# Receptance and gate input on 64 own tokens as matmul weights, with the token ahead of them summed by VectorE

**Trace summary.** The page is one execution under the profiler, slowest core; times in us unless marked ns, Lnnn a source line. Parts: engine busy times, 40 slices in busy tenths (PEclk is TensorE's granted clock), DMA queues, the critical chain, the costliest instruction groups (busy, mean ns, idle before and its releaser), DMA issues.

```text
span 844.2 us, 15120 instructions; the slowest of 8 cores (836.6 to 844.2 us)
## 1 busy us (share of the span) xinstructions
PE 724.8 (86%) x6814; PEld 448.3 (53%) x6814; DVE 255.5 (30%) x364; ACT 166.4 (20%) x271; POOL 48.8 (6%) x46
## 2 busy tenths in 40 slices
PE   4998989999999999999999999996766666666665
PEld 3888989779975555664465776432222122122111
DVE  3759677975322332113620242200000000000000
ACT  4374472021321211112200111210000000000000
POOL 0335413000000000000000000000000000000000
PEclk9999999999999999999999999999999999999999
DMA  8944444996578998899999999999999999999995
GB/s 275 340 159 150 160 152 158 290 331 241 181 235 264 314 341 299 281 341 341 342 346 338 334 342 343 344 336 337 338 346 341 330 344 341 346 324 346 344 346 187
DMA packets 34928, 250.07 MB, mean 296 GB/s; under 512 B 3952, under 2 KB 4080, under 8 KB 5040
## 3 DMA queue, kind: packets, MB, share of 16 engines
q1 hardware_dynamic: 34272, 246.14, 86.0%
q0 software_dynamic: 448, 2.88, 1.0%
q10 hardware_dynamic: 144, 0.08, 0.1%
HBM read 248.83 MB, written 0.26 MB: 295 GB/s over the span
## 4 chain that ended last, share of the span: by engine, by line
PE 58%; DMA 33%; DVE 6%; ACT 2%; issue 1%; SPq 0%; POOL 0%; DVEq 0%; ACTq 0%
PE st L467 21%; DMA ring<-in_panels 17%; PE st L439 7%; PE mb L496 7%; PE st L570 5%; DMA vT<-in_panels 4%; DMA ring<-in_out_panels 4%; DMA MTT<-in_panels 4%; DMA vecs<-in_out_panels 4%; PE st L805 3%; PE st L528 2%; PE st L529 2%; PE st L530 2%; PE st L450 2%; DVE wlo L1216 1%; PE mb L646 1%
## 5 line engine op out<-in xcount | busy, mean ns | idle before, releaser
L467 PE MATMUL st<-ring,vecs 128*64 128x512 f32 x336 | 80.5, 604 | 31.4 <-DMA ring<-in_panels 30.9
L528 PE MATMUL st<-xhi,whi 128*128 128x256 f32 x256 | 75.8, 296 | 7.9 <-DVE wlo L1216 5.7
L1541 DVE TENSOR_TENSOR chain<-st,vecs 128x256 f32<-128x256 f32 x11 | 4.7, 425 | 235.7 <-ACT vecs L1162 235.7
L529 PE MATMUL st<-xlo,whi 128*128 128x256 f32 x256 | 73.9, 289 | 0.0
L530 PE MATMUL st<-xhi,wlo 128*128 128x256 f32 x256 | 73.9, 289 | 0.0
L467 PE MATMUL st<-ring,hn 128*64 128x512 f32 x272 | 67.5, 607 | 0.0
L467 PEld LDWEIGHTS st<-ring,vecs 128*64 128x64 f32 x336 | 22.0, 136 | 79.1 <-issue 42.5
L439 PE MATMUL st<-hn,ring 128*128 128x256 f32 (+1 forms) x288 | 52.9, 346 | 11.2 <-DMA ring<-in_panels 11.2
L439 PEld LDWEIGHTS st<-hn,ring 128*128 128x128 f32 x288 | 46.2, 197 | 18.3 <-DMA ring<-in_panels 11.2
L528 PEld LDWEIGHTS st<-xhi,whi 128*128 128x128 f32 x256 | 50.4, 197 | 10.0 <-DVE wlo L1216 6.4
L876 ACT ACTIVATE by_tokens<-st,rs 128x512 f32<-128x512 f32 x23 | 15.8, 687 | 200.5 <-PE st L467 200.5
(11 more groups left out here) (328 smaller groups left out, 949.7 us busy)
## 6 DMA issues: line engine op xcount, KB each, us to landing
ring<-in_panels SPq DMA_DIRECT2D x133, 1024.0 KB, 15.4
vecs<-in_panels SPq DMA_DIRECT2D x25, 1024.0 KB, 25.5
MTT<-in_panels SPq DMA_DIRECT2D x14, 1024.0 KB, 30.8
kT<-in_panels SPq DMA_DIRECT2D x11, 1024.0 KB, 23.1
vT<-in_panels SPq DMA_DIRECT2D x11, 1024.0 KB, 22.0
hn<-in_panels SPq DMA_DIRECT2D x10, 1024.0 KB, 32.8
ring<-in_out_panels SPq DMA_DIRECT2D x7, 1024.0 KB, 34.0
gates<-in_panels SPq DMA_DIRECT2D x6, 1024.0 KB, 33.6
```

Source lines behind the costliest of these rows:

```text
L467: last = mm(b[halves[k % 2], :], tokens(k), w[:, k % KW * NC:(k % KW + 1) * NC], start=k < 2, stop=k >= kd - 2)
L528: mm(dst, w_hi, xhi[:, k, :], start=k == 0, stop=False)
L529: mm(dst, w_hi, xlo[:, k, :], start=False, stop=False)
```

**Starting point.**

| what | before |
|---|---|
| median of three runs | 845.5 us |
| profiled execution's own time | 846.32 us |
| its span (slowest core) | 844.2 us |
| PE busy | 724.8 us, 86% |
| DVE busy | 255.5 us, 30% |
| ACT busy | 166.4 us, 20% |
| HBM read | 248.83 MB, 295 GB/s over the span |
| the chain that ended last | PE 58%, DMA 33%, DVE 6%, ACT 2% |
| L570 matmuls (xg and r) | x320 records, 39.6 us |
| granted clock of the eight cores | 0.991 to 0.998 |

**Task.**

```python
hn = rms_norm(h, norm_mix[l])
proj = hn @ w_in[l]
q, k, v, p_rwkv, gates = jnp.split(proj, [...], axis=-1)
...
xs = p_rwkv + mu * (token_shift(p_rwkv) - p_rwkv)      # each token mixes with the token ahead of it
r, k, v, xw, xa, xg = jnp.split(xs, [i1, i2, i3, i4, i5], axis=-1)
...
g = jax.nn.sigmoid(xg) @ g2
...
y = wkv7_scan(r, decay, k, v, -kk, kk * ah)
bonus = jnp.sum(rh * kh * r_k, axis=-1, keepdims=True) * vh
return (y * lnx_w + lnx_b + bonus) * g
```

**Modification.** Receptance and gate input go through `narrow` and a similar `gate_lora_in`: 64 own tokens are the stationary operand, and 512 or 256 weight columns move. Their panels are loaded in another cut, with all columns of some of the feature tiles in a slot. The token ahead is computed on VectorE by `last_token`, 16 steps of 128x256 and 32 of 128x512, in which the weights times one column of hn are added up per partition; TensorE adds over the partitions in `last_sums`, and VectorE puts that column in front. A slot of these ten panels is loaded again only when TensorE and VectorE have both read it. The first eight gate panels go ahead of g2. The numbers of fill steps ahead of the small products are changed.

```diff
@@ -65,7 +65,7 @@
 ORDER = (["lw", "la"] + ["k"] * 4 + ["w2a2"] + ["k"] * 4 + ["v"] * 8 + ["ak"] * 2 + ["av"] * 2
-         + ["aq"] * 8 + ["xg"] * 2 + ["r"] * 8 + ["g2"] + ["gates"] * 32 + ["att_o"] * 8 + ["rwkv_o"] * 8
+         + ["aq"] * 8 + ["xg"] * 2 + ["r"] * 8 + ["gates"] * 8 + ["g2"] + ["gates"] * 24 + ["att_o"] * 8 + ["rwkv_o"] * 8
          + (["mix"] * 4 + ["xk"]) * 4 + ["xv"] + ["xq"] * 4 + ["xv"] * 3 + ["xo"] * 4 + ["ffn"] * (2 * KF))
@@ -79,10 +79,11 @@
-NARROW = {"aq": (2, KD), "gates": (8, KD), "att_o": (4, 8), "rwkv_o": (4, 8), "mix": (4, KD), "xq": (1, KD), "xo": (4, XH),
+NARROW = {"aq": (2, KD), "xg": (1, KD), "r": (2, KD), "gates": (8, KD), "att_o": (4, 8), "rwkv_o": (4, 8), "mix": (4, KD), "xq": (1, KD), "xo": (4, XH),
           "ffn": (2 * KF // 4, KD), "out": (2, KF)}
...
 KW = PW // NC
+GW = PW // (2 * P)
 CHUNK0 = {}
@@ -104,9 +105,9 @@
                         "fk1", "fk2"]}
-FILLS |= {"fv0": 3, "fv1": 3, "fv2": 3, "fv3": 3, "o": 4, "nrk": 1}
+FILLS |= {"fv0": 2, "fv1": 2, "fv2": 2, "fv3": 2, "o": 1, "nrk": 1}
 for _l in range(1, LEVELS):
-    FILLS |= {f"{n}_{_l}": 1 for n in ("x0", "x1", "x2", "x3", "z0", "z1", "z2", "z3")}
+    FILLS |= {f"{n}_{_l}": 1 for n in ("x0", "x1", "x2", "x3", "z0", "z2")}
 FILLS |= {"x0_2": 3, "x0_3": 3, "x0_5": 3}
@@ -114,7 +115,8 @@
 USES = (["lora", "k0", "k1"] + [f"lora2_{p}" for p in range(PAIRS)] + ["k2", "k3", "v0", "v1", "v2", "v3", "akv"]
-        + narrow_uses("aq") + ["xg", "r0", "r1", "g2"] + narrow_uses("gates") + narrow_uses("att_o") + narrow_uses("rwkv_o")
+        + narrow_uses("aq") + ["xg_raw0", "r_raw0", "xg0", "r_raw1", "r0"] + narrow_uses("gates")[:3] + ["g2"]
+        + narrow_uses("gates")[3:] + narrow_uses("att_o") + narrow_uses("rwkv_o")
         + ["mix_raw0", "xk0", "mix_raw1", "mix0", "mix_raw2", "xk1", "mix_raw3", "mix1", "xv0", "xv1"] + narrow_uses("xq")
@@ -123,7 +125,8 @@
          + [f"mak{g}" for g in range(4)] + ["rot_q", "rot_k", "v_T"] + [f"fb{j}" for j in range(3)]
-         + ["sc0", "sc1"] + [f"fk{j}" for j in range(3)] + [f"fv{j}" for j in range(4)] + ["pT0", "pT1", "o"])
+         + ["xg_prev", "sc0", "sc1"] + [f"fk{j}" for j in range(3)] + [f"fv{j}" for j in range(4)]
+         + ["r_prev", "pT0", "pT1", "o"])
 for _l in range(1, LEVELS):
@@ -153,13 +159,14 @@
     n = FILLED[step]
-    return AT_PANEL["xg"][0] + (n // 4 if n <= 44 else 11 + (n - 44) // 2)
+    return AT_PANEL["xg"][0] + (n // 2 if n <= 36 else 18 if n < 40 else 19 + (n - 40) // 2)
...
           AT_PANEL["xo"][-1] + 16]
+PREV = AT_PANEL["xg"] + AT_PANEL["r"]
 LATE = len(JOINS)
@@ -326,6 +333,9 @@
         halves = (slice(0, HD), slice(HD, P))
+        four_wide = lambda i: slot(i).rearrange("p (n k f) -> p k n f", n=4, k=KW)
+        two_wide = lambda i: slot(i).rearrange("p (n k f) -> p k n f", n=2, k=GW)
+        own_last = {"xg": flat(usb)[:, 0:2 * P], "r0": flat(state), "r1": flat(wsb)}
         pcol = lambda name, i=0: par[:, AT[name] + i:AT[name] + i + 1]
@@ -346,11 +356,20 @@
                     sp.wait_ge(s["panel_used"], BEFORE[i] + 1)
+                    if BEFORE[i] in PREV:
+                        sp.wait_ge(s["prev_part"], PREV.index(BEFORE[i]) + 1)
                 elif i in JOINS:
...
                 src = a["panels"][i] if i < SHARED else a["out_panels"][i - SHARED]
-                if i == PANELS - 1:
+                if i in PREV:
+                    n = 2 if i in AT_PANEL["xg"] else 4
+                    g, j = divmod(AT_PANEL["r"].index(i), 4) if n == 4 else (0, AT_PANEL["xg"].index(i))
+                    i0 = AT_PANEL["r"][4 * g] if n == 4 else AT_PANEL["xg"][0]
+                    src = a["panels"][i0:i0 + n][:, :, j * PW // n:(j + 1) * PW // n].rearrange("n p w -> p n w")
+                    sp.dma_start(split(slot(i), n), src).then_inc(panel_full[SLOT[i]], 16)
+                elif i == PANELS - 1:
                     sp.dma_start(slot(i)[:, 0:PW // 2], src[:, 0:PW // 2]).then_inc(s["last_half"], 16)
@@ -445,17 +464,17 @@
                 pe.wait_ge(s["raw_out"], n + 1)
-                for i in range(NC // CH):
+                for i in range((2 * P if name == "xg" else NC) // CH):
                     at = (c % 2) * NC // P + i // 2
...
-            def narrow(name, tokens, ready=None, turn_before=None, turn_last=True):
-                chunks, kd = NARROW[name]
-                for c in range(chunks):
+            def narrow(name, tokens, ready=None, turn_before=None, turn_last=True, chunks=None):
+                kd = NARROW[name][1]
+                for c in chunks or range(NARROW[name][0]):
                     b = use(f"{name}_raw{c}")
@@ -464,8 +483,8 @@
                             ready(k)
-                        last = mm(b[halves[k % 2], :], tokens(k), w[:, k % KW * NC:(k % KW + 1) * NC], start=k < 2,
-                                  stop=k >= kd - 2)
+                        columns = four_wide(at.n - 1)[:, k % KW, :, :] if name == "r" else w[:, k % KW * NC:(k % KW + 1) * NC]
+                        last = mm(b[halves[k % 2], :], tokens(k), columns, start=k < 2, stop=k >= kd - 2)
                         if k % KW == KW - 1:
@@ -559,20 +577,28 @@
             all_of(narrow("aq", mine, turn_last=False))
-            def shifted_own(names, panels):
-                per = panels // len(names)
-                for j in range(panels):
-                    if j % per == 0:
-                        b = use(names[j // per])
-                    w = take()
-                    for k in range(KD):
-                        last = mm(b[:, j % per * (CH + 1):(j % per + 1) * (CH + 1)], w[:, k * P:(k + 1) * P], with_last(k),
-                                  start=k == 0, stop=k == KD - 1)
-                        if k == KD - 1:
-                            last.then_inc(s["panel_used"], 1)
-                        if k % 4 == 3:
-                            yield
+            def gate_lora_in():
+                b = use("xg_raw0")
+                for k in range(KD):
+                    if k % GW == 0:
+                        take()
+                    last = mm(b[halves[k % 2], 0:2 * P], mine(k), two_wide(at.n - 1)[:, k % GW, :, :], start=k < 2,
+                              stop=k >= KD - 2)
+                    if k % GW == GW - 1:
+                        last.then_inc(s["panel_used"], 1)
+                    if k % 4 == 3:
+                        yield
+            def last_sums(name, accs, n):
+                b = begin(name)
+                pe.wait_ge(s["prev_part"], n)
+                for i, acc in enumerate(accs):
+                    for q in halves:
+                        last = mm(b[q, i:i + 1], acc[:, q], ones[:, 0:1], start=True, stop=True)
+                last.then_inc(s["work_done"], 1)
@@ -588,7 +614,9 @@
-            fillers = [shifted_own(["xg"], 2), shifted_own(["r0", "r1"], PAIRS), gate_lora(), narrow("gates", mine),
+            fillers = [gate_lora_in(), narrow("r", mine, turn_before=("xg", 0), turn_last=False),
+                       narrow("gates", mine, turn_before=("r", 1), turn_last=False, chunks=(0, 1)), gate_lora(),
+                       narrow("gates", mine, chunks=range(2, 8)),
                        narrow("att_o", lambda k: oT[:, k, :], turn_last=False)]
@@ -649,6 +677,7 @@
+            last_sums("xg_prev", [own_last["xg"][:, i * P:(i + 1) * P] for i in range(2)], 2)
             for n in range(2):
@@ -662,6 +691,7 @@
+            last_sums("r_prev", [own_last[f"r{i // 4}"][:, i % 4 * P:(i % 4 + 1) * P] for i in range(PAIRS)], 10)
             pe.wait_ge(s["probs"], 1)
@@ -980,18 +1011,20 @@
                     elif name == "xg":
-                        panels("xg", 2)
-                        copy(lg[:, :, :], split(bank("xg")[:, 0:2 * (CH + 1)], 2)).then_inc(s["xg_out"], 1)
+                        turned("xg", 1)
+                        copy(lg[:, :, 1:CH + 1], split(bank("xg0")[:, 0:2 * CH], 2)).then_inc(s["xg_out"], 1)
                         act.wait_ge(s["xg_out"], 1)
-                        act.sem_inc(bank_read("xg"), 1)
+                        act.sem_inc(bank_read("xg0"), 1)
+                    elif name.endswith("_raw"):
+                        raw(name[:-4], c)
                     elif name == "xg_act":
...
                     elif name == "r":
-                        panels("r", 4 * c + 4)
-                        copy(rT[:, 4 * c:4 * c + 4, :], split(bank(f"r{c}")[:, 0:4 * (CH + 1)], 4)).then_inc(s["r_out"], 1)
-                        act.wait_ge(s["r_out"], c + 1)
-                        act.sem_inc(bank_read(f"r{c}"), 1)
+                        turned("r", 2)
+                        copy(rT[:, :, 1:CH + 1], split(bank("r0")[:, :], 8)).then_inc(s["r_out"], 1)
+                        act.wait_ge(s["r_out"], 1)
+                        act.sem_inc(bank_read("r0"), 1)
                     elif name == "g2":
@@ -1333,6 +1366,32 @@
```

(53 more changed lines are left out.)

**Predicted.** TensorE was taken to set the pace from about 174 to 345 us, with transfers running full afterwards. The terms +14 + 3 - 7 - 10 - 3 gave -3 us, so 843 us was predicted, range 830 to 856.

**After the run.** About level: a run takes 0.42% more time than it did.

The changed kernel takes 848.38 us (median of 15 runs). Its ratio to the kernel before is 1.0042, with a 95% interval of 1.0022 to 1.0061: slower by some 3.5 us. In some executions of any kernel one die of the chip was slower than the other (ten of the 15 runs of before taken beside this one, median 862.24 us); the ratios leave these out, and where too few are left (experiments 5 and 6) the slowest core of the first die, cores 0 to 3, is compared instead.

What follows compares the result with a forecast made beforehand.

Steps and rivals of the forecast that it cites:

- the held slots: Slots of r, held until VectorE has read them, may let the gate panels come late; no size given.
- What bounds the stretch: From about 174 to 345 us TensorE sets the pace; time saved there moves the full transfers' start and the end.
- VectorE's price: 48 more steps, some 33 us, 23.5 us ahead of the rope's end; TensorE waits 11 to 15 us at scores or banks.
- The sum of the prediction: Over the whole kernel, +14 + 3 - 7 - 10 - 3, or -3 us: nearly nothing.
- TensorE's saving: Forty fill steps become twenty, some 20 us less; about 17 us net: 7 to attention output, 10 inversion, 3 behind.
- turns and small sums: Three turns and the small sums on TensorE give back some 3 us of its saving, an estimate.
- The strongest counter-case: VectorE's work fits into its waits, steps shift without loss, the full 17 us come through: 828 us.

Runs made afterwards that it cites:

- experiments 5 and 6: The kernel before with 48 VectorE steps and 22 extra matmuls in TensorE's waits, 926.13 us; the changed kernel with 19 such matmuls, 848.64 us.

**Why the prediction was wrong.**

**The main cause.** The change made the kernel 0.42% slower, about 3.5 us, because VectorE's new work, 48 steps that sum the token ahead, takes back almost all that TensorE saves, and what is added by holding the weight slots for VectorE tips the sum. With VectorE's steps left out the changed kernel took 0.9834 of the time before, 14.0 us less. With all steps put back on resident data, and the slots released by TensorE alone, it took 0.9989: the steps' time costs 13.1 us. The changed kernel itself is at 1.0042, another 4.5 us: the price of the held slots by these two kernels. The sum is -14.0 + 13.1 + 4.5 = +3.6 us.

**What bounds the stretch: right.** The prediction said that TensorE sets the pace up to some 345 us and that time moved there moves the end. The bytes moved by 400 us show how. Transfers from the start to 400 us, in this order: before, changed, changed without VectorE's steps, changed with its steps on resident data.

```profile
DMA packets 14374, 102.11 MB, mean 255 GB/s; under 512 B 1664, under 2 KB 1792, under 8 KB 2368
```
```profile
DMA packets 17578, 100.80 MB, mean 252 GB/s; under 512 B 1648, under 2 KB 1776, under 8 KB 6960
```
```profile
DMA packets 18293, 106.43 MB, mean 266 GB/s; under 512 B 1728, under 2 KB 1856, under 8 KB 7040
```
```profile
DMA packets 17668, 101.87 MB, mean 255 GB/s; under 512 B 1648, under 2 KB 1776, under 8 KB 6960
```

The kernel before moves the rest, 148.0 MB, in the 444.2 us that are left of its span, 333 GB/s. At that rate 1.31 MB less at 400 us are 3.9 us (the span grew by 3.7 us), and 4.32 MB more are 13.0 us (the span shrank by 12.9 us). With the steps on resident data the difference is 0.24 MB, 0.7 us, and the span is the same within 0.1 us. These are the slowest cores; the medians of all eight, 102.8, 101.7, 107.3 and 103.2 MB, go with the median spans in the same way (841.5, 844.2, 827.0 and 839.6 us).

**VectorE's price: right.** The forecast was 0.52 and 0.76 us a step, the end of the rope (the rotation of query and key, ahead of the scores) near 222 us and TensorE 11 to 15 us late at the scores. Measured were 0.52 us (six in 3.09) and 0.78 us, 224.45 us, and 14.0 us between the kernel with no steps and the one with steps on resident data. The wait came at the PSUM banks that VectorE hands back, one of the two places that the prediction named: TensorE waits 10.3 us in four waits, and 3.6 us are matmuls at the lower clock, in whose place it would have waited at the full one. The sum of the prediction held +14 us for it; 13.1 us reached the end.

**TensorE's saving: too large by 3 us.** The prediction took 20 us from it and gave back 3 for turns and small sums, 17 in all; 14.0 us reached the end. It forecast some 4 us of them up to the attention output (7 less the 3 given back), 10 in the inversion and 3 behind it. In the run without the steps the attention product starts 1.9 us earlier than before (242.43 against 244.34 us), and 1.58 us of what is missing are a wait for the second panel of xg, which was not in the sum. The first product behind the inversion comes at 330.53 us instead of 342.25 us, 11.7 us earlier, so the inversion gave 9.8 us. The remainder, 2.3 us, comes behind it.

**The step that failed: the held slots were left out of the sum.** They were named as a risk ("may also let the gate panels come late") and given no time. The kernel has seven slots there, ten panels of r and xg go through them, and VectorE is done with those of r 11 to 23 us after TensorE. In the changed kernel ten loads waited 51.9 us together for VectorE. That alone shows no price, as ten loads of the kernel before waited 57.7 us for TensorE; but from 160 to 260 us 25.8 MB arrived with the slots held and 29.6 MB with them free. TensorE waited 2.2 us for panels from 241 to 251 us, and 1.3 us or more there on each of the eight cores, where the kernel with free slots waited on none. The price is 4.5 us by the two ratios and 3.8 us by the medians of the times that they count (848.33 against 844.52 us). These waits show about half of it. The changed kernel is 4.2 us behind the one with free slots at the first product behind the inversion (348.97 against 344.80 us); the other 2.0 us are a wait for the second panel of xg that was 0.6 us longer, ahead of any held slot, and gaps for which the profile names no cause. Whether those come from the slots as well stays open. The terms together, 4.5 us left out, 3 us of saving too much and 0.9 us of VectorE's price too much, turn the forecast of -3 us into +3.6 us, within the stated range, but on the other side. Without the 4.5 us the changed kernel would have been at 0.9989, not slower.

**The strongest counter-case did not happen.** The prediction said that 828 us would come out if VectorE's steps fitted into its waits. They did not; even without the steps the time was 832.18 us.

**The clock was not the cause.** TensorE's granted clock is 0.66 on average from 200 to 220 us in the changed kernel, where it was 1.00 before. With its three waits filled by extra matmuls the clock stayed full, and TensorE waited longer for VectorE at the next products instead (1.68 and 0.65 us): from the product behind the first wait to the scores it took 22.1 us, as at the lower clock.

**What to carry to other kernels.**

When work moves from a busy engine to one that is idle over the whole span, count the second engine's work ahead of the product that the first one needs next: VectorE was busy 30% of this span, but was idle for only 6.0 us of the 27 us that mattered, from 176.9 to 203.75 us. A second reader of a buffer is a second holder of its slot; put its time into the sum, and ask when it gives the slot back, not only how long it reads. And look through a rearrangement for chains of waits: moving VectorE's steps for r behind the rope removed most of the waits for VectorE and took the kernel from 1.0042 to 1.039 of the time before, since each panel then needed a slot that was freed only after a product that needed the panel before it.

**What the runs showed of the hardware.**

Short waits of TensorE can cost far more than themselves. The kernel before with the 48 steps added waited 10.2 us, then ran at a granted clock of 0.50 for over 70 us while its matmuls were busy 20.00 of every 20 us, and ended 48 us later than the kernel before. The matmuls of that stretch had 64, 65 or (the scores and one group more) 128 moving columns. Without a wait ahead of them the same matmuls run at 1.00 in the kernel before. In the changed kernel, where the fill steps have 512 moving columns, the clock was back after two of them, at about 218 us. With the three waits filled, the long slow stretch still came in the kernel with 65 columns, behind a wait of 1.81 us; in the kernel with 512 a wait of 1.68 us was followed by matmuls at full clock. What keeps the clock low in the one and not in the other was not isolated.

The Trainium skill, "TensorE: Matmul & The Clock Gate", section "What's actually happening", says that the array's clock is halved by default and that activity releases it. The fall after a wait agrees with the trace. On the release the trace differs and decides: 20.00 us busy of 20 at a granted clock of 0.50, in three stretches in a row.
